# Delta rule: the inverse's levels update T alone and turn it by transposes

## What was changed

Levels 1 to 5 correct T alone. From level 2 on, TensorE transposes T by four transposes into a second bank, right after `lx` of the same head, and ScalarE copies the result over the old transpose after its copy of `x`; `tx` waits for this copy. The last level turns the T of the level before, and then corrects the transpose as it did. At level 1, T's transpose is still that of level 0. The mask of the query-key product (`upper_kq`), which reads the bank that the transposes now use, moves ahead of the levels.

```diff
-            T_STEPS += [f"x{l}", f"tx{l}"]
-            A_STEPS += [f"x{l}"]
-            V_STEPS += [f"u{l}"] + ["at"] * (l == 1)
+            T_STEPS += [f"x{l}"] + [f"tr{l - 1}"] * (l > 1) + [f"tx{l}"]
+            A_STEPS += [f"x{l}"] + [f"tt{l - 1}"] * (l > 1)
+            V_STEPS += [f"u{l}"]
...
                         nc.scalar.activation(four(s.x), ps[:, b, :], ACT.Copy).then_inc(dA[p].sem, 1)
-                    each(x)
+                        if l > 1:
+                            act.wait_ge(dT[p].sem, dT[p].done(r, f"tr{l - 1}"))
+                            nc.scalar.activation(four(s.tt), ps[:, b + 1, :], ACT.Copy).then_inc(dA[p].sem, 1)
+                    each(x, 1 if l == 1 else 2)
...
                 for fn, steps in ((vb, 2), (bkk, 1), (diff, 1), (lower, 1), (level0, 2),
-                                  (t1, 1)):
+                                  (t1, 1), (upper_kq, 1)):
...
                         if l < LEVELS - 1:
-                            less(s.t.rearrange("p c t -> p (c t)"), 0, 0)
-                        less(s.tt.rearrange("p c t -> p (c t)"), 1, 256).then_inc(dV[p].sem, 1)
+                            less(s.t.rearrange("p c t -> p (c t)"), 0, 0).then_inc(dV[p].sem, 1)
+                        else:
+                            less(s.tt.rearrange("p c t -> p (c t)"), 1, 256).then_inc(dV[p].sem, 1)
                     each(up)
-                    if l == 1:
-                        each(upper_kq)
...
                         four(b, lambda c: s.lk[:, c, :], lambda c: s.t[:, c, :]).then_inc(dT[p].sem, 1)
 
+                        if l > 1:
+                            pe.wait_ge(dV[p].sem, dV[p].done(r, "at"))
+                            four(b + 1, lambda c: s.t[:, c, :]).then_inc(dT[p].sem, 1)
+
                     def tx(p, h, s, b):
-                        pe.wait_ge(dA[p].sem, dA[p].done(r, f"x{l}"))
-
+                        pe.wait_ge(dA[p].sem, dA[p].done(r, f"x{l}" if l == 1 else f"tt{l - 1}"))
                         for c in range(TT):
                             if l < LEVELS - 1:
-                                mm(ps[:, b + 2, c * 64:(c + 1) * 64], s.tt[:, c, :], pair_side(s.x[:, c, :], l, 0))
-                        for c in range(TT):
-                            last = mm(ps[:, b + 2, 256 + c * 64:256 + (c + 1) * 64], s.x[:, c, :], pair_side(s.tt[:, c, :], l, 1))
+                                last = mm(ps[:, b + 2, c * 64:(c + 1) * 64], s.tt[:, c, :], pair_side(s.x[:, c, :], l, 0))
+                            else:
+                                last = mm(ps[:, b + 2, 256 + c * 64:256 + (c + 1) * 64], s.x[:, c, :],
+                                          pair_side(s.tt[:, c, :], l, 1))
                         last.then_inc(dT[p].sem, 1)
```

More of the change, by code:

```diff
@@ L316, in program @@
         V_STEPS = ["vb", "gu", "bkk", "diff", "l", "ltm", "tt", "t"]
+        V_STEPS += ["at"]
         for l in range(1, LEVELS):
-            T_STEPS += [f"x{l}", f"tx{l}"]
-            A_STEPS += [f"x{l}"]
-            V_STEPS += [f"u{l}"] + ["at"] * (l == 1)
+            T_STEPS += [f"x{l}"] + [f"tr{l - 1}"] * (l > 1) + [f"tx{l}"]
+            A_STEPS += [f"x{l}"] + [f"tt{l - 1}"] * (l > 1)
+            V_STEPS += [f"u{l}"]
         T_ENDS, A_ENDS = [[], []], [[], []]
@@ L1572, in _ @@
                 for fn, steps in ((vb, 2), (bkk, 1), (diff, 1), (lower, 1), (level0, 2),
-                                  (t1, 1)):
+                                  (t1, 1), (upper_kq, 1)):
                     each(fn, steps)
-                    if r and fn is t1:
+                    if r and fn is upper_kq:
                         z_low(r - 1)
```

## What the kernel has to compute

```python
lower = jnp.where(strict, jnp.einsum("bhnid,bhnjd->bhnij", k_beta, k) * decay, 0.0)
eye = jnp.eye(CHUNK, dtype=jnp.float32)
t_inv = lax.linalg.triangular_solve(eye + lower, jnp.broadcast_to(eye, lower.shape),
                                    left_side=True, lower=True, unit_diagonal=True)
u = jnp.einsum("bhnij,bhnjd->bhnid", t_inv, v_beta)
w = jnp.einsum("bhnij,bhnjd->bhnid", t_inv, k_beta * jnp.exp(gc)[..., None])
```

## The kernel as it stood

| | |
|---|---|
| time, median of 3 runs | 2587.57 us (2579.15 to 2588.16) |
| span of the profiled execution | 2536.8 us |
| TensorE busy over the span | 2393.9 us (94%) |
| the four rounds of the delta rule, about | 351 to 567 us of the span |
| TensorE busy from 443.12 to 465.69 us (levels 2 to 5 of the second round) | 22.39 of 22.57 us |
| VectorE, ScalarE, GpSimd busy in the same stretch | 7.22, 4.78, 10.88 us |
| granted clock of TensorE in the same stretch | 1.00 of full speed |

### One profiled run, no edit

One profiled execution on the slowest core, in us unless ns is written; L12 is line 12 of the kernel. 1 busy time (PEld: TensorE's weight loads), 2 busy tenths in 40 slices (PEclk: granted clock), 3 DMA queues, 4 the chain that ended last, 5 costly groups with the idle time before them and its releaser, 6 DMA issues.

```text
span 2536.8 us, 36820 instructions
## 1 busy us (share of the span) xinstructions
PE 2393.9 (94%) x12698; PEld 2000.8 (79%) x12698; DVE 1700.6 (67%) x3051; ACT 1114.3 (44%) x2046; POOL 910.1 (36%) x814
## 2 busy tenths in 40 slices
PE   7999999999999999999999999988888889999997
PEld 5888778888888787779999999866666668876676
DVE  5762245554479777786888867798898883346754
ACT  4433333333343333776566633443333353256653
POOL 4000012223200000006777665677777630124422
PEclk9999999999999999999999999999999999999998
DMA  4222211112232445997999999999999932531241
GB/s 180 98 91 99 91 59 51 40 37 84 100 105 79 137 149 176 396 396 244 357 324 330 350 366 356 364 361 387 388 386 388 392 129 100 166 121 59 63 150 42
DMA packets 190652, 519.52 MB, mean 205 GB/s; under 512 B 25824, under 2 KB 79200, under 8 KB 189632
## 3 DMA queue, kind: packets, MB, share of 16 engines
q1 hardware_dynamic: 139360, 351.95, 38.8%
q0 software_dynamic: 46560, 139.10, 15.2%
q10 hardware_dynamic: 4608, 26.92, 2.6%
HBM read 456.54 MB, written 56.62 MB: 202 GB/s over the span
## 4 chain that ended last, share of the span: by engine, by line
PE 67%; DVE 16%; DMA 9%; issue 3%; POOL 3%; ACT 2%; SPq 0%; DVEq 0%; ACTq 0%; POOLq 0%
PE ps L2111 65%; DMA work<-gate_matrix 7%; DVE work L1845 3%; DVE look_lo L1704 2%; POOL acts L685 1%; DVE up_lo L1872 1%; PE ps L2673 1%; DMA work<-dram_stream,acts 1%; DVE act_lo L1878 1%; DVE work L1867 1%; DVE work L1723 1%; DVE work L1715 1%; DVE work L1717 1%; POOL work L759 1%; DVE work L1720 1%
## 5 line engine op out<-in xcount | busy, mean ns | idle before, releaser
L694 POOL DMA_INDIRECT work<-dram_stream,acts x256 | 341.6, 1334 | 411.4 <-PE ps L2111 238.0
L2111 PE MATMUL ps<-x_hi,down_hi 128*128 128x384 f32 (+1 forms) x1120 | 401.2, 358 | 5.1 <-DVE ring_lo L1697 5.1
L2111 PE MATMUL ps<-x_hi,ring_lo 128*128 128x384 f32 (+1 forms) x1136 | 400.6, 353 | 0.0
L2111 PE MATMUL ps<-x_lo,down_hi 128*128 128x384 f32 (+1 forms) x1120 | 394.5, 352 | 0.0
L1845 DVE SCALAR_TENSOR_TENSOR work<-work,acts 128x1024 f32<-128x1024 f32 x254 | 325.3, 1281 | 18.4 <-DMA work<-dram_stream,acts 12.6
L2111 PE MATMUL ps<-xn_lo,w_hi 128*128 128x512 f32 x728 | 285.8, 393 | 0.0
L2111 PE MATMUL ps<-xn_hi,w_hi 128*128 128x512 f32 x672 | 273.3, 407 | 10.4 <-ACT work L1261 7.2
L1039 ACT ACTIVATE down_hi<-ring 128x1024 fp32r<-128x1024 f32 x128 | 135.8, 1061 | 323.7 <-PE ps L2111 323.2
L2111 PE MATMUL ps<-xn_hi,ring_lo 128*128 128x512 f32 x696 | 275.2, 395 | 0.0
L2111 PE MATMUL ps<-work 128*128 128x128 f32 (+7 forms) x1912 | 261.7, 305 | 5.8 <-DVE work L1597 1.7
L2111 PE MATMUL ps<-up_hi,act_hi 128*128 128x512 f32 x512 | 213.2, 416 | 55.2 <-DVE act_lo L1878 54.0
(11 more groups left out here) (450 smaller groups left out, 4822.1 us busy)
## 6 DMA issues: line engine op xcount, KB each, us to landing
ring<-dram_stream SPq DMA_DIRECT2D x529, 512.0 KB, 5.4
hidden<-acts SPq DMA_DIRECT2D x128, 192.0 KB
gate_matrix<-work ACTq DMA_DIRECT2D x4, 4096.0 KB, 16.0
work<-hidden SPq DMA_DIRECT2D x32, 512.0 KB, 12.8
work<-gate_matrix SPq DMA_DIRECT2D x32, 512.0 KB, 14.9
look_values<-acts ACTq DMA_DIRECT2D x24, 256.0 KB, 5.9
work<-dram_stream,acts POOLq DMA_INDIRECT x256, 7.8
mix_gates<-work SPq DMA_DIRECT2D x16, 256.0 KB, 3.2
```

Of the source, the lines that this page charges most:

```text
L694: pool.indirect_dma_start(ROW[:, n % ROWS, :], None, up_rows, bass.IndirectOffsetOnAxis(ap=ROW_IDX[:, 1 - second, col:col + 1], axis=0))\
L2111: return nc.tensor.matmul(o, lhsT, rhs, start=start, stop=stop, skip_group_check=True)
```

## Timing with the edit

Run time went down by 0.63%.

The changed kernel took 2564.59 us (median of 9 runs, 2557.47 to 2582.18) beside 2585.31 us of the kernel before in the same set (9 runs, 2577.69 to 2588.16): a ratio of 0.9937, 95% interval 0.9916 to 0.9958, or 16 us off 2585 (interval 11 to 22, which holds the 20.7 us between the medians).

What follows compares the result with a forecast made beforehand. TensorE was taken to bound the levels of the inverse: 5.1 us a round gives 20.6 us in four rounds, less 4 us for the new ScalarE copy, leaving about 16.5 us; predicted 2571 us, between 2562 and 2581.

Steps and rivals of the forecast that it cites:

- TensorE sets the pace in the levels: Levels of the inverse: the chain of waits runs on TensorE alone, 48 product instructions in 5.60 us a level of both heads.
- 16 products fewer give 1.87 us a level and 8 transposes more cost 0.84: TensorE, products out of levels 1 to 5, transposes into levels 2 to 6: 5.1 us a round, 20.6 us in four.
- the second head's new ScalarE copy holds TensorE up by 0.2 us in 20 levels, 4 us: Between transposes and correction: the 0.60 us copy ends about 0.2 us after TensorE finishes the first head's shorter correction.
- the chain of waits does not pass through VectorE's subtractions: Levels of the inverse: VectorE loses one of two subtractions per head and level, counted as no gain.
- the query-key mask can move ahead of the levels at no price: Mask moved ahead of the levels: no cost was listed; the rest of the kernel should move forward unchanged.

## Looking back

### Why the prediction was right, and which of its terms were not

The main cause of the measured outcome is that TensorE runs fewer instructions in the levels of the inverse, where it sets the pace: a level of two heads fell from 5.64 to 4.61 us, and the levels of four rounds from 133.6 to 117.3 us, 16.3 us of a kernel that became 16 us faster (ratio 0.9937). With the removed products put back alone, the kernel took 2589.11 us, 1.0057 of the kernel before.

The forecast was 2571 us, 16.5 us off, inside 2562 to 2581; measured were 2564.59 us against a set of runs whose median for the kernel before was 2585.31. Point by point:

- That TensorE sets the pace in the levels: right in the main. VectorE's second subtraction, put back alone, made a level 0.12 us longer, and four rounds about 3 us.
- That 16 products fewer give 1.87 us a level and 8 transposes more cost 0.84: nearly right. Groups of 16 weight loads start 1.78 us apart, two times four transposes take 0.88. For the products the forecast took the length of a group's row, 1.87, for its price, and rows of neighbours overlap. Over 20 levels that is 35.6 us gained, where 37.4 were forecast, and 17.6 paid, where 16.8 were.
- That the second head's new ScalarE copy holds TensorE up by 0.2 us in 20 levels, 4 us: right. TensorE waits 0.18 us for it. In the last level of a round 0.13 us of that stood there before the change (1.02 us for eight weight loads, in place of 0.89), so that the copy added about 3.1 us.
- That the chain of waits does not pass through VectorE's subtractions, which put their share at nothing: this step failed. In the kernel before, the second head's products waited 0.30 us for VectorE in each of 20 levels, 6.0 us together. The first head's transposes now fill this time; with both subtractions put back, no wait stood at this place either. Neither the busy share of TensorE (22.39 of 22.57 us) nor the chain shows the wait, since a product's row reaches past the moment at which the next could start; the steps between the weight loads show it.
- That the query-key mask can move ahead of the levels at no price: this failed too. In three rounds level 1 waits 1.5 us for VectorE, 4.6 us together. The forecast looked at where the mask moved from and not at what it pushed back. With the mask ahead of them, VectorE's splits of the last round's output fall into the time of GpSimd's masks, and take 2.90 us instead of 1.28. Turning mask and splits around alone removed the wait in every round (2555.28 us, ratio 0.9915), and so did putting the splits behind level 1 (2552.4 us, ratio 0.9923).

Added up, 35.6 - 17.6 - 3.1 + 6.0 - 4.6 are 16.3 us, what the levels lost. The mechanism was the one that was forecast, but that the sum came out so near is partly luck: 6.0 us were gained and 4.6 us lost by two waits of VectorE's that the forecast had at nothing.

The Trainium skill, SBUF — State Buffer, section "Who interferes with whom", "Practical consequences", states that a VectorE instruction with two inputs in SBUF contends with a GpSimd instruction that reads SBUF, that one with at most one input there, outside VectorE's two-port modes, does not, and that the order of issue decides who is blocked. The traces agree on all three: 0.68 against 1.2 to 1.8 us for the split behind GpSimd, 0.68 for the mask beside it, and 1.83 against 1.27 us for GpSimd behind the split.

The Trainium skill, Perfetto Trace Analysis, section "Transposes", advises a transpose rather than a standard product where data is to be turned. No run here turns the matrix by a standard product. What this case shows is that turning it took 0.88 us a level for two heads, and the product that kept its turned copy up to date 1.78.

### What to carry to other kernels

Where two forms of one matrix are kept and TensorE is the limit, turning one form can cost less than computing both; here it needed 8 instructions in place of 16, and the copy out of PSUM hid behind the other head's products but for 0.18 us. An engine that looks busy all the time can still wait: compare the steps between the starts of like groups. When an instruction of VectorE moves, look at those that it pushes along and at what GpSimd does at their new time. Compare profiles of one set of runs: a span from another execution had the sign of this change wrong.

### What the runs showed of the hardware that was not expected

The same split of 128x512 took 0.68 us, or 1.2 to 1.8 us, by whether GpSimd had begun its operation before it. In a stream without waits TensorE's price of an instruction was the same for three kinds: eight weight loads of products with 64 columns or with 128 were followed after 0.88 to 0.90 us, four of transposes after 0.44, all 0.11 us each. The mean of the kernel before, 0.117 us (5.60 us for 48), is higher because a wait of 0.30 us is in it. And a stretch of about 28 us, in which TensorE waited for nothing that the trace shows, while the clock granted to it fell to 0.50 (the lower of its two levels, 1.2 of 2.4 GHz), stood in the expert part of both kernels; its cause stays open.
